# Filling products in quarters of a unit between the two products of an inverse level

## The diff under test

The table counts in quarters of a unit, six products each (`early_parts`, and the loop over k on TensorE). All amounts double, and two kinds of places are new. `rw first` (levels 1 to 3 of the first pair) and `rw gap` (level 4 of the three others) stand between the two products of a level; each takes one quarter from the block that stood beside that level. `rw fin 0`, ahead of the last pair's first new values, had nothing, and now takes one of the two quarters of `rw fin 1`. All other places keep their products.

```diff
 EARLY = [
-    [("rw lora", 2), ("rw kk", 2)] + [(("rw kn", x_), 2) for x_ in range(2)]
...
-    + [("rw pro", 2)] + [(("rw lev", i), 1) for i in range(1, RW_LEVELS - 1)]
-    + [((what, c), 1) for c in range(PAIRS - 1) for what in ("rw lo", "rw mid", "rw hi")]
-    + [(("rw fin", k), n) for k, n in enumerate((0, 1, 2, 1, 1))]
...
+    + [("rw pro", 4)] + [((what, i), 1) for i in range(1, 4) for what in ("rw first", "rw lev")] + [(("rw lev", 4), 2)]
+    + [((what, c), n) for c in range(PAIRS - 1) for what, n in (("rw lo", 2), ("rw mid", 1), ("rw gap", 1), ("rw hi", 2))]
+    + [(("rw fin", k), n) for k, n in enumerate((1, 1, 4, 2, 2))]
...
         if E_RW <= u < E_RW + 8:
-            parts.append((u // 2, u, 0, "rw", True, True))
+            parts += [(u // 2, u, 2 * x_, "rw", x_ == 0, x_ == 1) for x_ in range(2)]
         else:
-            parts += [(u // 2, u, 4 * half, "h", half == 0, half == 1) for half in range(2)]
+            parts += [(u // 2, u, 2 * x_, "h", x_ == 0, x_ == 3) for x_ in range(4)]
...
-                    for k in range(k0, k0 + 4):
+                    for k in range(k0, k0 + 2):
...
-            def last_levels(n, fourth, fifth):
+            def last_levels(n, fourth, between, fifth):
 
                 early(fourth)
                 level_t(n, 4)
                 if n + 1 < PAIRS:
                     values_by_token(n + 1)
+                if between:
+                    early(between)
                 level_p(n, 4)
...
             for i in range(1, 4):
                 level_t(0, i)
+                early(("rw first", i))
                 level_p(0, i)
                 if i < 3:
                     early(("rw lev", i))
-            last_levels(0, ("rw lev", 3), ("rw lev", 4))
+            last_levels(0, ("rw lev", 3), None, ("rw lev", 4))
...
-                last_levels(c + 1, ("rw mid", c), ("rw hi", c))
+                last_levels(c + 1, ("rw mid", c), ("rw gap", c), ("rw hi", c))
```

More of the change, by code:

```diff
@@ L63 @@
 EARLY = [
-    [("rw lora", 2), ("rw kk", 2)] + [(("rw kn", x_), 2) for x_ in range(2)]
-    + [(("rw sums", n, x_), 2) for n in range(3) for x_ in range(2)]
-    + [("rw pro", 2)] + [(("rw lev", i), 1) for i in range(1, RW_LEVELS - 1)]
-    + [((what, c), 1) for c in range(PAIRS - 1) for what in ("rw lo", "rw mid", "rw hi")]
-    + [(("rw fin", k), n) for k, n in enumerate((0, 1, 2, 1, 1))]
[L69 to L72, removed]
+    [("rw lora", 4), ("rw kk", 4)] + [(("rw kn", x_), 4) for x_ in range(2)]
+    + [(("rw sums", n, x_), 4) for n in range(3) for x_ in range(2)]
+    + [("rw pro", 4)] + [((what, i), 1) for i in range(1, 4) for what in ("rw first", "rw lev")] + [(("rw lev", 4), 2)]
+    + [((what, c), n) for c in range(PAIRS - 1) for what, n in (("rw lo", 2), ("rw mid", 1), ("rw gap", 1), ("rw hi", 2))]
+    + [(("rw fin", k), n) for k, n in enumerate((1, 1, 4, 2, 2))]
+    + [("rw mean", 4), ("rw bv", 2), ("rw var", 2), ("rw g", 8), ("rw past", 8), ("rw end", 0)],
+    [(("hg z", 0), 4), (("hg z", 1), 4)] + [(("hg sc", lev), 2) for lev in range(1, LEVELS + 1)]
+    + [("hg past", 4), ("hg left", 2)] + [(("hg tok", c), 2) for c in range(TB)] + [("hg ss", 4), ("hg end", 0)],
+    [(("da", t), 4 if t % 8 in (2, 5) else 2) for t in range(4 * TB)] + [(("da", 4 * TB + 1), 4), (("da", 4 * TB + 2), 4)]
     + [("da end", 0)],
@@ L1135, in _ @@
                 take_o(c)
+                early(("rw gap", c))
                 early(("rw hi", c))
@@ L1752, in _ @@
                 level(0, i)
+                if i < 4:
+                    early(("rw first", i))
                 if i < RW_LEVELS - 1:
@@ L2226, in early @@
                                       (inputs[source][0][:, k, :], inputs[source][1][:, k, :]),
-                                      begins and k == k0, ends_ and k == k0 + 3)
+                                      begins and k == k0, ends_ and k == k0 + 1)
                     if ends_:
```

## What the kernel has to compute

```python
u = h.astype(dt) @ w_in[l]                 # 512 x 1024 by 1024 x 8448: all mixers' inputs and the gates
...
def step(state, inp):                      # RWKV-7, one token
    r_t, w_t, k_t, v_t, kk_t, a_t = inp
    sa = jnp.einsum('bhvk,bhk->bhv', state, -kk_t)
    state = (state * w_t[:, :, None, :] + sa[..., None] * (kk_t * a_t)[:, :, None, :]
             + v_t[..., None] * k_t[:, :, None, :])
    return state, jnp.einsum('bhvk,bhk->bhv', state, r_t)
_, o = lax.scan(step, s0, xs)
```

## Where the time went without the edit

| what | before |
|---|---|
| time, median of 3 | 1115.84 us |
| the profiled execution's own time | 1114.14 us |
| its span | 1112.3 us |
| TensorE busy with products | 1069.2 us (96%) |
| VectorE busy | 612.5 us (55%) |
| ScalarE busy | 455.8 us (41%) |
| TensorE on the chain that ended last | 78% |
| granted TensorE clock, of full speed | 0.996 |

### Profiler output for the unedited kernel

How to read it: one execution, slowest core, us unless ns; L and a number is a source line. 1 busy time by engine, 2 the same in 40 slices (tenths; PEclk the granted TensorE clock), 3 DMA queues, 4 the chain that set the end, 5 groups by cost and what they waited for, 6 DMA issues and landing times.

```text
span 1112.3 us, 17107 instructions
## 1 busy us (share of the span) xinstructions
PE 1069.2 (96%) x7129; PEld 864.1 (78%) x7129; DVE 612.5 (55%) x830; ACT 455.8 (41%) x574; POOL 28.7 (3%) x46
## 2 busy tenths in 40 slices
PE   4999999999999998999999999999999999999997
PEld 2788777788877787787777777888888888878885
DVE  3378884466525369847656378663443533242336
ACT  5422643224323466655555564471222122222233
POOL 0200001000000000020000010000000000000000
PEclk9999999999999999999999999999999999999999
DMA  9977534201107331177221494404343323222201
GB/s 336 314 249 243 161 114 128 88 30 49 59 22 252 108 105 66 50 240 260 95 86 48 142 330 156 149 20 135 130 147 118 132 96 105 85 98 92 96 19 76
DMA packets 106773, 145.37 MB, mean 131 GB/s; under 512 B 3252, under 2 KB 86440, under 8 KB 106696
## 3 DMA queue, kind: packets, MB, share of 16 engines
q1 hardware_dynamic: 93544, 109.25, 29.7%
q0 software_dynamic: 5664, 21.38, 5.7%
q10 hardware_dynamic: 7488, 13.63, 3.3%
HBM read 128.53 MB, written 15.73 MB: 130 GB/s over the span
## 4 chain that ended last, share of the span: by engine, by line
PE 78%; DVE 11%; ACT 5%; DMA 2%; issue 1%; SPq 1%; ACTq 0%; POOL 0%; DVEq 0%
PE bank L2125 77%; DVE wlo L1402 1%; DVE Z L1402 1%; DMA qk<-early_out 1%; DMA cond<-in_ada_w 1%; DVE q_lev L1402 1%; DVE near L1869 1%; ACT whi L900 1%; SPq L786 1%; ACT gate_row L915 1%; DVE SC L1402 1%; DVE mg L1402 1%; DVE Hb L1839 0%; ACT LX L1074 0%; DVE U L1402 0%
## 5 line engine op out<-in xcount | busy, mean ns | idle before, releaser
L2125 PE MATMUL bank<-hhi,whi 128*128 128x512 f32 (+1 forms) x800 | 318.0, 397 | 2.7 <-ACT gate_row L915 2.0
L2125 PE MATMUL bank<-hhi,wlo 128*128 128x512 f32 (+1 forms) x800 | 309.5, 387 | 0.0
L2125 PE MATMUL bank<-hlo,whi 128*128 128x512 f32 (+1 forms) x800 | 309.1, 386 | 0.0
L1402 DVE TENSOR_TENSOR wlo<-raw,whi 128x2048 fp32r<-128x2048 f32 (+1 forms) x78 | 166.0, 2129 | 247.9 <-ACT whi L900 247.1
L900 ACT ACTIVATE whi<-raw 128x2048 fp32r<-128x2048 f32 (+1 forms) x78 | 139.2, 1785 | 237.2 <-PE bank L2125 183.6
L2125 PEld LDWEIGHTS bank<-hhi,whi 128*128 128x128 f32 x800 | 150.8, 188 | 40.4 <-issue 5.4
L2125 PEld LDWEIGHTS bank<-hhi,wlo 128*128 128x128 f32 x800 | 150.7, 188 | 31.1
L2125 PEld LDWEIGHTS bank<-hlo,whi 128*128 128x128 f32 x800 | 150.9, 189 | 29.0 <-issue 0.7
L2125 PE MATMUL bank<-whi,d_hi 128*128 128x512 f32 x160 | 63.2, 395 | 1.2 <-DVE hid L1402 1.2
L2125 PE MATMUL bank<-whi,d_lo 128*128 128x512 f32 x160 | 63.1, 395 | 0.0
L2125 PE MATMUL bank<-wlo,d_hi 128*128 128x512 f32 x160 | 63.1, 395 | 0.0
(11 more groups left out here) (361 smaller groups left out, 1542.4 us busy)
## 6 DMA issues: line engine op xcount, KB each, us to landing
raw<-in_w_in SPq DMA_DIRECT2D x33, 1024.0 KB, 5.9
raw<-in_f_in SPq DMA_DIRECT2D x22, 1024.0 KB, 5.0
raw<-in_ada_w SPq DMA_DIRECT2D x16, 1024.0 KB, 5.2
early_out<-gate_row ACTq DMA_DIRECT2D x52, 256.0 KB, 2.1
raw<-in_f_out SPq DMA_DIRECT2D x11, 1024.0 KB, 4.9
cond<-in_ada_w SPq DMA_DIRECT2D x8, 1024.0 KB, 10.9
sg<-early_out POOLq DMA_DIRECT2D x4, 1536.0 KB, 10.9
raw<-in_w_out SPq DMA_DIRECT2D x4, 1024.0 KB, 5.2
```

The lines of the kernel that those rows point to most:

```text
L1402: return v.tensor_tensor(out_, a, b, op)
L2125: return t.matmul(out_, lhsT, rhs, start=start, stop=stop, skip_group_check=True)
```

## A guess before measuring

The prediction took TensorE to bound the kernel from about 196 to 345 us. Stalls of 4.0 us less 1.3 us for cuts gave a 2.7 us gain; 1115.84 - 2.7 gave about 1113.1 us, range 1110.3 to 1115.8.

## On the chip

Run time stayed within half a per cent, down by 0.28%.

The kernel after takes 1110.45 us (median of 20 runs, 1108.93 to 1116.65); the kernel before takes 1113.32 us (median of 20 runs of the same series, 1111.40 to 1118.73). The ratio is 0.9972, with a 95% interval of 0.9960 to 0.9984: a small gain of 2.9 us that is clear of the noise.

A forecast was written before the change was run, and what follows sets the result against it.

The forecast's parts named there:

- the mechanism: On TensorE, 196 to 345 us: half of each twelve-product filling block, set into the stall, fills the waits, 4.0 us together.
- all three terms of the sum: Whole kernel: base 1115.84 us, less 4.0 us of filled stall, plus 1.3 us for the changes of shape at the cuts.
- Six products cover either hand-over: In each inverse level: six products last 1.4 us, covering the 0.70 us hand-over and, with the second product, X's 2.00 us.
- The size of the stall: TensorE, 196 to 345 us: six waits for the copy into LX, 3.3 us, and one for the right-hand side, 0.7 us.
- The price of a cut: On TensorE: entering a block takes 0.33 us and leaving 0.32 instead of 0.229, together 0.19 us per cut, 1.3 us for seven.
- The absolute time: Whole kernel: 1115.84 us less a gain of 2.7 us gives about 1113.1 us.
- Within 0.5%: Whole kernel: time within 0.5% of before, chance 0.93; faster by over 0.5% had 0.05, slower by over 0.5% 0.02.
- The feared delay of VectorE: In the shorter levels: a panel's 2.3 us subtraction ahead of the awaited copy, 6.9 us at three places, about 1120 us.

## Review

### Why the prediction was right about the mechanism and wrong in the terms of its sum

**The cause of the gain is the filled stalls.** The inverse is built in levels, for four pairs of chunks in turn. At each level TensorE forms two products, with ScalarE's copy into LX between them and VectorE's copy into X behind them. TensorE's waits for the copy into LX and for the right-hand side of the last new values fell from 4.0 to 0.2 us, and the stretch that holds them from 129.17 to 125.97 us. With the new places left empty and the table still counted in quarters the stretch was 129.19 us and the time that of before (ratio 1.0004, 0.9990 to 1.0018). With the first pair's three levels filled alone the stretch was 127.48 us, 1.69 us shorter, and the same three levels are 1.72 us shorter in the kernel after.

**The step that failed is the sizing: all three terms of the sum were off.** The prediction took a gain of 4.0 us of stall less 1.3 us for the cuts from a base of 1115.84 us. The runs showed a base of 1113.32 us, 4.8 us of filled stall and 1.7 us for the cuts. The base alone put the forecast, 1113.1 us, within 0.2 us of what the kernel before takes, so as a time it stood for next to no change, while the change took off 2.9 us. The other two errors cancelled by luck.

**Six products cover either hand-over: right.** The prediction held that the copy into X, done 2.00 us after the second product of a level begins, is outlasted by that product and six more. In the kernel after, the copy ended 0.66 us before it was needed at the first level. With all twelve products moved and none left there, a wait of 0.89 us for this copy came up in place of the other, and the first level took 6.07 us instead of 5.93 before and 5.34 after: in a level the twelve products only pay when they are cut. That kernel took 1117.64 us, 0.44% more than before (0.28% to 0.60%), but by the trace 3.1 of the 5.0 us lost came from the order of ScalarE and VectorE around the last new values and 1.8 from the levels.

**The size of the stall was wrong.** The prediction took 4.0 us, the sum of the idle time that the profile shows ahead of the products. That has an error each way. First, 0.17 us of it belong to level 4 of the first pair, where nothing was put. Second, and larger, the idle time is counted from the modelled end of a product, which lies behind the moment when the next could start. At level 4 of the second pair the products' row shows 0.17 us of idle time and the weight loads' row 0.41 us. The timelines of that place before the change, of products and of weight loads (the counts are those inside the window shown):

```profile
251.02 0.66 PE L2341 MATMUL bank<-cst,V 128*128 128x128 f32 x4
251.85 0.33 PE L2125 MATMUL bank<-LX,XT 64*64 64x64 f32 x4 [0.17 <-ACT LX L1074]
```

```profile
251.02 0.42 PEld L2341 LDWEIGHTS bank<-cst,V 128*128 128x128 f32 x4
251.85 0.25 PEld L2125 LDWEIGHTS bank<-LX,XT 64*64 64x64 f32 x6 [0.41 <-ACT LX L1074]
```

After the change filling stands in that place:

```profile
246.32 0.66 PE L2346 MATMUL bank<-cst,V 128*128 128x128 f32 x4
246.73 0.48 PE L2130 MATMUL bank<-hhi,whi 128*128 128x512 f32 x1
```

It begins 0.41 us after the start of those four products, not 0.66, so the stall was about 0.83 - 0.41 = 0.42 us. By the prediction's numbers this cut would have lost 0.02 us (0.17 - 0.19); it gained 0.20 us, and the one in the third pair, where the timeline of the products shows no wait, gained 0.16. Read from starts, the seven filled stalls (levels 1 to 3 of the first pair, level 4 of the other three, and the last new values) are 0.83, 0.76, 0.83, 0.42, 0.35, 0.83 and 0.74 us, 4.8 us in all. The Trainium skill, Perfetto Trace Analysis, section "Identifying the Most-Contended Engine", says that TensorE's matmul busy share is not a good measure of how close a kernel is to roofline, because pipelined instructions look smaller in the trace, and points to MFU (the products' work as a share of the peak) and the busy share of the weight loads instead. For idle time the weight loads were the nearer row here too: over the seven stalls they show 5.0 us and the products' rows 3.8. The direction differs at the place above, where the products' records are the longer ones, 0.66 us against 0.42 us of weight loads.

**The price of a cut was too low.** The prediction read 0.19 us. An extra cut at a place without a stall lengthened twelve products from 2.95 to 3.19 us, so 0.24 us; with seven cuts 1.7 us instead of 1.3. The change itself shows the same: beside the first level two blocks of six take 3.18 us together, where the block of twelve took 2.94. A part of the miss is the mean pace of 0.229 us against which the prediction set the entry and the exit of a block. In the block of twelve behind the first level before (203.03 us), the four steps after the entry take 0.232 us each and the six later ones 0.227, and a block of six has only the slower ones. The sum becomes 4.8 - 1.7 = 3.1 us, against 3.20 in the trace. The predicted gain of 2.7 us thus came out near the 2.9 us of the two medians because a stall that was read too small met a cut that was read too cheap, and that was luck.

**The absolute time stood on a base that was too high.** 1113.1 us was reckoned from 1115.84 us, a median of three runs, and two of these three are among the four slowest of twenty. The twenty runs of the same kernel gave 1113.32 us, so the measured 1110.45 us lies 2.65 us under the forecast and only just above the lower end of the range, 1110.3, although the change itself was forecast within 0.2 us.

**"Within 0.5%", at a chance of 0.93, is where the ratio lies, but it isn't a standstill.** The ratio 0.9972 has an interval of 0.9960 to 0.9984 that leaves out 1. A reader who took the chances for "no change" would have been misled; the sum of the prediction said faster, and that was so.

**The feared delay of VectorE didn't come, by a small margin.** The prediction priced a panel's subtraction of 2.3 us falling ahead of the copy that the next level waits for. In the first pair it ended at 216.87 us in the kernel after, 0.74 us before the next copy into X; before, that margin was 1.82 us. Delays of the same kind did appear when all twelve products were put ahead of the last new values. On ScalarE an eviction and a panel split went first, and TensorE waited 2.65 us; on VectorE the subtraction and other work went ahead of the state's update, and TensorE waited another 1.12 us.

### What to carry to other kernels

Where a chain of short steps hands over twice per step and independent work is at hand, a block that overfills one hand-over is worth cutting so that each gets just enough; the cut costs 0.24 us here and the stall was worth 0.35 to 0.83 us, so every one of the seven paid. Size a stall on TensorE by the starts of its products, not by the idle time behind a modelled end (4.8 us against 3.8 here); the idle time of the weight loads, 5.0 us, comes nearer. Before a block is moved, look where the unit then ends, since that moves an eviction, a panel split and a subtraction in the other engines' orders. For a change this small, take the base from more than three runs: a median of three was 2.5 us too high here, nearly as much as the gain.

### What the runs showed that was not expected

The first product of the inverse begins at 198.14, 198.37, 198.44, 200.05, 200.42 and 204.71 us in the six profiled executions, a spread of 6.6 us ahead of anything that the change touches. That is twice the gain, so the span of one profile can't judge a change of this size, while the stretch behind it can: its length was 129.17 us and 129.19 us in the two kernels whose order is alike, though one began 4.7 us later. What makes the start vary wasn't tried.

Entering and leaving a block of filling has a price of its own on TensorE: in the first level of the kernel after, the block of 128x512 products behind 64x64 ones takes 0.34 us to its second start (199.52 to 199.86) instead of 0.23, and 0.33 us from its last start to the next 64x64 product. Whether the change of shape makes this price, or the change of operands that comes with it, wasn't tried.
